# Folding the pooling's linear map into the weights of group a

**Profile.** How to read it: one execution, slowest core, us unless ns; L and a number is a source line. 1 busy time by engine, 2 the same in 40 slices (tenths; PEclk the granted TensorE clock), 3 DMA queues, 4 the chain that set the end, 5 groups by cost and what they waited for, 6 DMA issues and landing times.

```text
span 428.1 us, 7386 instructions; the slowest of 8 cores (426.6 to 428.1 us)
## 1 busy us (share of the span) xinstructions
PE 398.0 (93%) x2424; PEld 215.4 (50%) x2424; DVE 241.3 (56%) x415; ACT 182.0 (43%) x323; POOL 117.7 (27%) x157
## 2 busy tenths in 40 slices
PE   0279999999999999999999999999999999999993
PEld 0243745444555665555555555555555555444441
DVE  0252665567889796943323232223367557788885
ACT  0616746887634323333222222221212221677775
POOL 1300640166810863020132221242113223200000
PEclk9997999999999999999999999999999999999999
DMA  7999997749995160085070000049750421497434
GB/s 164 225 289 344 238 161 133 190 56 162 172 158 81 17 85 2 0 113 84 2 96 10 0 2 0 2 47 158 141 198 2 113 83 57 96 309 292 162 160 168
DMA packets 28057, 51.07 MB, mean 119 GB/s; under 512 B 1522, under 2 KB 18290, under 8 KB 28004
## 3 DMA queue, kind: packets, MB, share of 16 engines
q0 software_dynamic: 17744, 18.88, 31.9%
q1 hardware_dynamic: 10132, 31.46, 22.7%
q10 hardware_dynamic: 144, 0.26, 0.2%
HBM read 60.65 MB, written 9.28 MB: 163 GB/s over the span
## 4 chain that ended last, share of the span: by engine, by line
PE 80%; DMA 6%; DVE 5%; POOL 3%; issue 3%; ACT 2%; DVEq 0%; ACTq 0%; POOLq 0%
PE pbk L366 39%; PE pbk L555 12%; PE pbk L517 7%; PE pbk L442 7%; PE pbk L522 7%; DMA w_scale<-w_ada 6%; PE pbk L464 5%; DVE psw L724 2%; DVE apool L733 1%; PE pbk L504 1%; PE pbk L453 1%; POOL psumT L1015 1%; PE pbk L400 1%; PE pbk L420 1%; POOL pfx L1009 1%
## 5 line engine op out<-in xcount | busy, mean ns | idle before, releaser
L1042 POOL TENSOR_TENSOR mergedT<-sma,smb 128x412 bf16<-128x412 bf16 (+1 forms) x40 | 41.9, 1047 | 136.7 <-DVE smb L894 136.7
L891 DVE TENSOR_TENSOR sma<-pbk,sma 128x412 bf16<-128x412 f32 (+1 forms) x40 | 23.5, 587 | 92.7 <-PE pbk L517 91.8
L366 PE MATMUL pbk<-hT,w_ma 128*128 128x412 bf16 (+1 forms) x320 | 62.4, 338 | 0.0
L366 PE MATMUL pbk<-hT,w_mb 128*128 128x412 bf16 (+1 forms) x320 | 62.4, 337 | 0.0
L656 ACT ACTIVATE sma<-pbk 128x412 bf16<-128x412 f32 (+1 forms) x40 | 20.6, 515 | 90.5 <-PE pbk L366 90.3
L555 PE MATMUL pbk<-w_out,mergedT 128*128 128x512 bf16 x256 | 55.4, 379 | 0.0
L366 PEld LDWEIGHTS pbk<-hT,w_ma 128*128 128x128 bf16 x320 | 31.0, 98 | 25.2 <-issue 0.9
L366 PEld LDWEIGHTS pbk<-hT,w_mb 128*128 128x128 bf16 x320 | 31.2, 98 | 24.7
L555 PEld LDWEIGHTS pbk<-w_out,mergedT 128*128 128x128 bf16 x256 | 25.0, 98 | 30.1
L442 PE MATMUL pbk<-hT,w_a 128*128 128x512 bf16 (+1 forms) x160 | 32.7, 357 | 2.3 <-DVE w_a L772 1.2
L517 PE MATMUL pbk<-sga,w_bab 128*128 128x412 bf16 (+1 forms) x160 | 34.4, 337 | 0.0
(11 more groups left out here) (158 smaller groups left out, 536.6 us busy)
## 6 DMA issues: line engine op xcount, KB each, us to landing
xin<-xp SPq DMA_DIRECT2D x8, 512.0 KB, 15.7
xhi<-xp SPq DMA_DIRECT2D x8, 512.0 KB, 17.8
w_f<-w_out SPq DMA_DIRECT2D x2, 2048.0 KB, 10.9
xlo<-xp SPq DMA_DIRECT2D x8, 512.0 KB, 11.4
yp<-xhi SPq DMA_DIRECT2D x8, 512.0 KB, 5.7
yp<-xlo SPq DMA_DIRECT2D x7, 512.0 KB, 2.6
w_scale<-w_ada POOLq DMA_DIRECT2D x2, 1024.0 KB, 21.5
wa_f<-w_in SPq DMA_DIRECT2D x2, 1024.0 KB, 23.9
```

Source lines behind the costliest of these rows:

```text
L366: ins = e.matmul(bk[:, 0:c1 - c0], w[:, k, j * 128:(j + 1) * 128], hT[:, k, c0:c1], start=k == 0, stop=k == 7)
L891: e.tensor_tensor(sma[n % 3][:, 0:w], bk[:, 0:w], sma[n % 3][:, 0:w], ALU.mult).then_inc(s("t1"), up("t1", (i, p)))
L1042: e.tensor_tensor(mergedT[:, i, c0:c1], sma[n][:, 0:c1 - c0], smb[n][:, 0:c1 - c0], ALU.add).then_inc(s("merged"), up("merged", (i, p)))
```

**Old kernel.**

| | us |
|---|---|
| median of 3 runs | 430.34 (429.74 to 430.46) |
| the profiled execution | 429.63 |
| its span, slowest core | 428.1 |
| TensorE busy | 398.0 (93%) |
| VectorE busy | 241.3 (56%) |
| ScalarE busy | 182.0 (43%) |
| GpSimd busy | 117.7 (27%) |

**Reference program.**

```python
def pool_mixer(a, prefix, pos0, pool_w, pool_b, pool_scale):
    # group k: mean over the last WINDOWS[k] = 2, 4, 8, 16 positions, minus the token
    ...
    pooled = jnp.concatenate(outs, axis=-1).astype(a.dtype) - a
    y = jnp.einsum('btgc,gcd->btgd', pooled.reshape(B, T, G_A, GC_A), pool_w) + pool_b
    return y.reshape(B, T, D_A) * pool_scale, ext[:, -P:]

def layer(x, c, prefix, pos0, ...):
    mod = jax.nn.silu(c) @ w_ada + b_ada
    shift, scale, gate = jnp.split(mod, 3, axis=-1)
    h = rmsnorm(x, norm_gain) * (1.0 + scale[:, None]) + shift[:, None]
    z = h @ w_in                                   # 1024 -> 4608
    a, ga, u, v, gb, ma, mb = jnp.split(z, ..., axis=-1)
    ya, new_pool = pool_mixer(a, prefix, pos0, ...)
    ya = ya * jax.nn.silu(ga)
    yb, new_v = spatial_gate(u, v, ...)
    yb = yb * jax.nn.silu(gb)
    merged = jax.nn.sigmoid(ma) * (ya @ w_branch_a) + jax.nn.sigmoid(mb) * (yb @ w_branch_b)
    return x + gate[:, None] * (merged @ w_out), new_pool, new_v
```

**Patch.** The linear map of the pooling is multiplied into W_a: for each group, TensorE multiplies the channel-major W_a by `pool_w`, and the product, scaled, becomes `w_a`. The scale of the channels and the 1/w of the window go into the eviction of a. The matmuls by `pool_w_bf` leave the ga stage, and VectorE reads `apool` there. The samples and the last 16 rows need the unmapped a: the plain W_a is loaded a second time, in bf16, and their product moves into the v stage; the samples' pooled values get a small product by `pool_w_bf` ("pool s") in the u stage.

```diff
-    order = [("const", "first"), ("c",), ("W", "scale0"), ("W", "scale1"), ("const", "negh")]
+    order = [("const", "first"), ("c",), ("W", "pw"), ("W", "scale0"), ("W", "scale1"), ("const", "negh")]
...
-    order += [("T", 0), ("T", "s"), ("warm", 10, 0), ("E", 0), ("E", "s"), ("mod", "scale", 0), ("mod", "scale", 1), ("wa", 0)]
-    order += [("a", g, 0, 0) for g in range(4)] + [("wa", 1)]
+    order += [("T", 0), ("T", "s"), ("warm", 10, 0), ("E", 0), ("E", "s"), ("cast", 0), ("mod", "scale", 0), ("mod", "scale", 1), ("wa", 0), ("pscw",)]
+    order += [("a", g, 0, 0) for g in range(3)] + [("cast", 1), ("wa", 1), ("a", 3, 0, 0)]
...
-    order += pair(14) + [("wa", "s"), ("a", 0, 2), ...
+    order += pair(14) + [("a", 0, 2), ...
...
-        if b == 0:
-            order += [("const", "load")]
+        if b == 0:
+            order += [("const", "load"), ("W", "a_s")]
+        if b == 2:
+            order += [("a", "s")]
         order += [("W", ("u", "gb", "ga", "ma0")[b])]
...
-    order += [("v", SAMPLE), ("vn", 14), ("tail",), ("vn", 15), ("vn", SAMPLE)]
+    order += [("v", SAMPLE), ("vn", 14), ("tail",), ("vn", 15), ("vn", SAMPLE), ("raw",)]
...
+            if (g, p) == (0, 2):
+                order += [("pool s",)]
... TensorE
+            elif stage == "wa":
+                pe.wait_ge(s("d_pw"), 16)
+                pe.wait_ge(s("castD"), at("castD", half))
+                pe.wait_ge(s("castA"), at("castA", half))
+                for i in range(4):
+                    k = 4 * half + i
+                    bk = bank(("wa", k), "waD" if k % 2 == 0 else "waA", k)
+                    for g in range(4):
+                        ins = e.matmul(bk[:, g * 128:(g + 1) * 128], waT[:, half, g, i * 128:(i + 1) * 128], pool_w_bf[:, g, :],
+                                       start=True, stop=True)
...
             elif stage == "a" and at_[0] == "s":
-                pe.wait_ge(s("wa_s"), at("wa_s", 1))
-                pe.wait_ge(s("hs17"), at("hs17", 1))
+                pe.wait_ge(s("d_wa_s"), 16)
+                pe.wait_ge(s("hs32"), at("hs32", 1))
...
+            elif stage == "pool s":
+                bk = bank("pool s", "mixed_s", 0)
+                pe.wait_ge(s("raw_s"), at("raw_s", 0))
+                for g in range(4):
+                    ins = e.matmul(bk[:, g * NS:(g + 1) * NS], pool_w_bf[:, g, :], raw_s[:, g, :], start=True, stop=True)
...
-                bk = bank(("pool_w", g, p), "ya", (g, p))
-                pe.wait_ge(s("pooled"), at("pooled", (g, 0)))
-                pe.wait_ge(s("pooled"), at("pooled", (g, 1)))
-                e.matmul(bk[:, 0:c1 - c0], pool_w_bf[:, g, :], apool[:, g, c0:c1], start=True, stop=True).then_inc(
... ScalarE; VectorE casts and evicts the other half in the same way
+            elif stage == "cast":
+                half = at_[0]
+                act.wait_ge(s(f"d_aT{half}"), 16)
+                e.activation(waT[:, half, 2:4, :], waT_f[:, half, 2:4, :], AF.Copy).then_inc(s("castA"), up("castA", half))
...
-                    e.activation(slot_of["a"][:, k, :], wa_f[:, k, :], AF.Copy, scale=s1[:, k, 16:17]).then_inc(s("waA"), up("waA", k))
+                    bk = full(("wa", k))
+                    e.activation(slot_of["a"][:, k, :], bk[:, :], AF.Copy, scale=s1[:, k, 16:17]).then_inc(s("waA"), up("waA", k))
... VectorE
+            elif stage == "raw":
+                dve.wait_ge(s("psum"), at("psum", 0))
+                dve.wait_ge(s("aT"), at("aT", 0))
+                for g, w in enumerate(WINDOWS):
+                    ins = e.scalar_tensor_tensor(raw_s[:, g, :], aT[:, g, 0:NS], 1.0 - w, psumT[:, g, :], ALU.mult, ALU.add)
+                ins.then_inc(s("raw_s"), up("raw_s", 0))
... GpSimd
+                if name == "pw":
+                    e.dma_start(out=pool_w_bf[:, :, :], in_=pw_l).then_inc(s("d_pw"), up("d_pw", 0, 16))
+                    continue
+                if name == "a_s":
+                    pool.wait_ge(s("bank"), at("bank", ("mod", "shift", 0)))
+                    e.dma_start(out=wa_s[:, :, :], in_=w_from["a"]).then_inc(s("d_wa_s"), up("d_wa_s", 0, 16))
+                    continue
...
-            elif stage == "wa" and at_[0] == "s":
-                    e.tensor_copy(wa_s[:, ks, :], wa_f[:, ks, :]).then_inc(s("wa_s"), up("wa_s", half))
... SyncE, behind x tiles 0 to 3 and the samples' x
-                        e.dma_start(out=wa_f[:, 4 * half:4 * half + 4, :], in_=w_from["a"][:, 4 * half:4 * half + 4, :]).then_inc(
-                            s(f"d_wa{half}"), up(f"d_wa{half}", 0, 16))
+                        e.dma_start(out=waT_f[:, half], in_=waT_l[:, half]).then_inc(s(f"d_aT{half}"), up(f"d_aT{half}", 0, 16))
```

More of the change, by code:

```diff
@@ L24 @@
 SAMPLE = 16
-K_SHIFT, K_SCALE, K_NG, K_PB, K_PSC, K_LNG, K_LNB, K_W00, K_INVC, K_ALL = 0, 8, 16, 24, 28, 32, 36, 40, 44, 108
+K_SHIFT, K_SCALE, K_NG, K_PB, K_PSC, K_LNG, K_LNB, K_W00, K_INVC, K_INVW, K_ALL = 0, 8, 16, 24, 28, 32, 36, 40, 44, 108, 112
 NC_MOD, NC_GATE = 17, 17
@@ L82, in _consts @@
         invcw[g] = w / np.minimum(np.arange(16) + 1, w).astype(np.float32)
-    return ident, tril_t, invcw.reshape(1, 64)
+    invw = np.array([[1.0 / w for w in WINDOWS]], np.float32)
+    return ident, tril_t, invcw.reshape(1, 64), invw
 def emit(count):
@@ L103, in emit @@
     w_in = din("w_in", [D, DIN])
-    pw_l = din("pw_l", [128, 512])
-    psc_row = din("psc_row", [1, 512])
+    waT_l = din("waT_l", [128, 2, 4, 512])
+    pw_l = din("pw_l", [128, 4, 128])
     lng_row = din("lng_row", [1, 512])
@@ L172, in emit @@
     pb2 = const("pb2", [128, 4], F32)
-    hs17 = const("hs17", [128, 8, NC_MOD], BF16)
+    pscw = const("pscw", [128, 4], F32)
     s1 = const("s1", [128, 8, NC_MOD], F32)
@@ L181, in emit @@
     eps_t = const("eps_t", [128, 1], F32)
-    beta = const("beta", [128, 4], F32)
     psumT = const("psumT", [128, 4, NS], F32)
@@ L191, in emit @@
     xn_s = sb("xns", [NS, D], BF16, O_RING + 5 * SLOT)
-    wa_f = sb("wa_f", [128, 8, 512], F32, O_C)
-    wa_s = sb("wa_s", [128, 8, 512], BF16, O_RING + 6 * SLOT)
+    hs32 = sb("hs32", [128, 8, 32], BF16, O_TEMP + 6144)
+    raw_s = sb("raw_s", [128, 4, NS], BF16, O_TEMP + 6656)
+    mixed_s = sb("mixed_s", [128, 4, NS], BF16, O_TEMP + 6784)
+    waT_f = sb("waT_f", [128, 2, 4, 512], F32, O_C)
+    waT = sb("waT", [128, 2, 4, 512], BF16, O_RING + 6 * SLOT)
+    wa_s = sb("wa_s", [128, 8, 512], BF16, O_RING + 3 * SLOT)
     vg = [sb(f"vg{i}", [128, 512], F32, O_TEMP + 8192 + i * 2048) for i in range(3)]
@@ L198, in emit @@
     h_mid = sb("hmid", [128, 8, NS], F32, O_TEMP + 13344)
-    stg_pw = sb("stg_pw", [128, 512], F32, O_UG + 8192)
-    stg_psc = sb("stg_psc", [128, 512], F32, O_UG + 10240)
     stg_sw = sb("stg_sw", [128, 4, 128], F32, O_UG + 12288)
@@ L248, in emit @@
         w_from[name] = w_in_v[:, :, col:col + 512]
-    w_last = {"scale0": ("mod", "scale", 1), "scale1": ("mod", "scale", 1), "shift0": ("mod", "shift", 0),
+    w_last = {"scale0": ("mod", "scale", 1), "scale1": ("mod", "scale", 1), "shift0": ("a", "s"),
               "shift1": ("mod", "shift", 1), "a": ("a", 3, 3), "v": ("v", SAMPLE), "u": ("u", 3, 4), "gb": ("gb", 3, 4), "ga": ("ga", 3, 4),
@@ L273, in emit @@
     order += [("X", 12), ("a", 2, 1, 1), ("T", 2), ("E", 2), ("X", 13)] + pair(12) + [("a", 3, 1, 1), ("X", 14), ("X", 15)]
-    order += pair(14) + [("wa", "s"), ("a", 0, 2), ("a", 1, 2), ("T", 3), ("E", 3), ("a", 2, 2), ("a", 3, 2), ("a", 0, 3), ("a", 1, 3)]
-    order += [("mod", "shift", 0), ("mod", "shift", 1), ("R", 0), ("a", 2, 3), ("a", 3, 3), ("R", "s"), ("R", 1), ("a", "s"), ("R", 2), ("R", 3)]
+    order += pair(14) + [("a", 0, 2), ("a", 1, 2), ("T", 3), ("E", 3), ("a", 2, 2), ("a", 3, 2), ("a", 0, 3), ("a", 1, 3)]
+    order += [("mod", "shift", 0), ("mod", "shift", 1), ("R", 0), ("a", 2, 3), ("a", 3, 3), ("R", "s"), ("R", 1), ("R", 2), ("R", 3), ("hs",)]
     for b in range(4):
@@ L421, in pe_program @@
                 ins.then_inc(s("bank"), up("bank", ("mod", which, half)))
+            elif stage == "wa":
[9 more added lines that the diff above has]
+                                       start=True, stop=True)
+                    ins.then_inc(s("bank"), up("bank", ("wa", k)))
+                if half:
+                    n_bank[0] += 4
             elif stage == "a" and at_[0] == "s":
                 bk = bank(("a", "s"), "aT", 0)
-                pe.wait_ge(s("wa_s"), at("wa_s", 1))
-                pe.wait_ge(s("hs17"), at("hs17", 1))
+                pe.wait_ge(s("d_wa_s"), 16)
+                pe.wait_ge(s("hs32"), at("hs32", 1))
                 for g in range(4):
                     for k in range(8):
-                        ins = e.matmul(bk[:, g * NC_MOD:(g + 1) * NC_MOD], wa_s[:, k, g * 128:(g + 1) * 128], hs17[:, k, :],
-                                       start=k == 0, stop=k == 7)
```

(77 more changed lines are left out.)

**After the run.** Change in run time: +4.5%.

The changed kernel took 449.83 us (449.40 to 450.23), beside 430.40 us of the kernel before, measured with it: a ratio of 1.0454, 95% interval 1.0436 to 1.0472. It is slower by 19.4 us, about twice what was forecast, and outside the range of 434 to 446.

A forecast was written before the change was run, and what follows sets the result against it. From 31 us TensorE hardly pauses, so its own work and new waits met in order count. 430.3 - 3.6 + 2.5 + 7 + 3 + 2 = 441.2, less about 0.5 of small work elsewhere; predicted 440.5 us, range 434 to 446.

The forecast's parts named there:

- The gain: ga stage: 20 pooling matmuls of 0.18 us each disappear, all on the path, 3.6 us saved.
- The early cost: After 31 us: 32 added matmuls of 128 columns, 2.2 us, partly hidden, with pooling weights loaded ahead and casts; taken as +2.5 us.
- The wait for the second W_a load: After v tile 11: TensorE wants the samples' unscaled W_a at 94.0 us, it lands at about 101; 7 us of standstill.
- The wait for the raw sums: u stage, after three pieces: TensorE waits for the samples' raw sums, which need GpSimd's prefix sums; another 3 us.
- The clock: After the pauses in v and u: the clock probably falls as it did at 31 us; 2 to 3 us.
- the two later waits add up: v and u stages: the standstill for W_a, 7 us, and that for the raw sums, 3 us, enter the sum separately.

**Why the prediction missed.**

The main cause of the 19.4 us: three waits of TensorE, which works through its list in order. It waits for the scale weights, which land 7.8 us later than before; for a second load of W_a, 7.4 us; and for the samples' raw sums (the windowed sums that their small product by `pool_w_bf` reads), 4.2 us. After the last two it runs for a time at the lower clock. With the folding kept but W_a read in runs of 2 KB, the pooling weights' load put behind the scale weights, the second W_a load issued right after the shift product and the samples' small product put behind u, the kernel took 434.26 us in place of 449.83: 15.6 of the 19.4 us lay in these four placements. Step by step:

- **The gain, 3.6 us from the 20 pooling products that leave the ga stage: right.** From the start of ga to the start of the merge it took 31.4 us and now takes 27.9, 3.5 us less.
- **The early cost, 2.5 us for the product into W_a: the step that failed.** It measured 9.0 us at the shift product (67.2 to 76.2 us), of which 7.8 are the later landing of the scale weights and 1.2 come after their product. The prediction counted the added matmuls, the casts and a load of the pooling weights ahead of the scale weights; for the W_a load itself it had no term. That load keeps its bytes and its place, but its layout changed from runs of 2 KB to runs of 8 KB, on a queue that shares the DMA engines with the scale weights. Between 18 and 28 us that queue's packets grew from 1.8 to 6.0 KB, the scale weights' share of the engines' time fell from 58.9% to 43.4%, and they landed at 35.84 us in place of 28.01. With W_a read in runs of 2 KB and nothing else altered, they landed at 31.70 us and the kernel took 445.65 us. The x tiles behind W_a on its queue, which now go out earlier, are a part of it: with tiles 4 to 15 held back the scale weights landed at 32.30 us and the kernel took 447.06. The pooling weights' load ahead of them, which the prediction did name, is the smaller part: moved behind them alone it made the scale product 1 to 2 us earlier (33.8 to 35.6 us over eight cores, beside 35.3 to 36.0 in the changed kernel and 35.6 to 37.9 in two others with the early loads unaltered, on the same chip as this one) and left the kernel at 450.08 us; moved together with W_a in runs of 2 KB it brought that product to 28.1 to 30.3 us, where it was 28.0 to 29.0 before the change. What W_a's own long packets cost apart from the x tiles was not measured by itself.
- **The wait for the second W_a load, 7 us: right in mechanism and size.** It was issued at 97.29 us, 9.0 us after the 88.3 that was assumed, but TensorE came to it later by about as much (102.0 for 94.0 us). It took 12.1 us (11.7 for the comparable load before), and TensorE stood still for 7.4 us.
- **The wait for the raw sums, 3 us: right in mechanism, a little small.** It was 4.2 us. With the small product that needs them moved behind u, and nothing else, the kernel took 444.79 us.
- **The clock, 2 to 3 us, of which the sum took 2: sized too small.** About 2 us after the standstill for W_a; in u, first to last matmul start took 34.8 us for 28.6, of which 4.4 us are the wait and its small product, so about 1.8 us more. Together 3.8 us.
- **That the two later waits add up: right as they stood in this kernel, but they are not independent.** With the small product behind u the wait for W_a stayed at 7.4 us; with the second W_a load issued early instead, its wait vanished, but the wait for the raw sums grew from 4.2 to 7.4 us, and the kernel still took 445.52 us.

The terms as measured are 9.0 before the shift, 9.4 in v, 5.1 in u, 0.1 in gb and -3.5 in ga: 20.1 us at the merge, beside a span longer by 20.4. The forecast of a slowdown was right, and its size half of what came, most of the difference being the early cost, 9.0 us for 2.5.

The folding does not pay here even with these four placements undone: at 434.26 us it stays 0.87% (0.72 to 1.02) above the kernel before. On its slowest core W_a landed at 31.83 us and then had to be cast and multiplied, so that the main work of group a began at 35.08 us, where on the same core it had begun at 31.98. Its merge then started 5.2 us later than before on that core, and only 0.1 us later on the best of the eight; what would be left of the 3.9 us with a better early stage was not measured.

**What to carry to other kernels.**

A load's layout is part of its price even where bytes and place stay: longer runs on one queue can, as here, take engine time from another queue that carries something more urgent, so look at packets and shares by queue in the stretch where the first operand lands. When work is moved to a new place in an in-order engine's list, put the time at which each operand becomes ready beside the time at which the engine gets there. And take away neighbouring waits together: one of them removed alone may only lengthen the next.

**What was not expected of the hardware.**

- A plain load slowed an urgent one by being laid out better for itself. W_a's two halves took 22.8 and 25.1 us to land before, in runs of 2 KB, and 21.1 and 25.0 in runs of 8 KB; with the channel-major W_a in runs of 2 KB it was 25.3 and 27.0 on the slowest core. The few us gained for W_a were of no use, as its product then waited for the scale weights, whose second half went from 25.5 to 32.8 us.
- How early SyncE gets its loads out hangs on the layout of the load ahead: with no semaphore to wait for, the issue of x tiles 4 to 7 took until 23.7 us before and until 9.4 us after, and with W_a back in runs of 2 KB until 25.8. What holds it there no run shows directly. The SyncE part of the timeline, before and then after (start us, us, what):

```profile
7.19 16.55 SPq L1055 DMA_DIRECT2D xin<-xp  x4
```

```profile
6.90 2.47 SPq L1091 DMA_DIRECT2D xin<-xp  x4
```

- GpSimd's prefix sums ran faster while VectorE did little: 7.7 us before (111.36 to 119.04), VectorE busy for 5.37 of them, with one addition taking 2942 ns, and 4.4 us after (125.9 to 130.3), VectorE busy for 1.48, the longest operation taking 0.80 us. The Trainium skill, "GPSIMD Engine Reference", section "Key points", says that GpSimd shares its SBUF interfaces with VectorE and that VectorE instructions of some kinds contend there; the two durations agree with it, though TensorE and ScalarE were less busy too and no run separates these.
